# Dot products read token rows from SBUF, two PSUM banks go to turned keys, and the gate chain moves beside the projections

**Trace summary.** The page is one execution under the profiler, slowest core; times in us unless marked ns, Lnnn a source line. Parts: engine busy times, 40 slices in busy tenths (PEclk is TensorE's granted clock), DMA queues, the critical chain, the costliest instruction groups (busy, mean ns, idle before and its releaser), DMA issues. The chain is left out here.

```text
span 2608.8 us, 23477 instructions
## 1 busy us (share of the span) xinstructions
PE 2008.3 (77%) x7374; PEld 1022.1 (39%) x7374; DVE 1425.3 (55%) x3263; ACT 730.0 (28%) x1746; POOL 1375.1 (53%) x1415
## 2 busy tenths in 40 slices
PE   5979799587988667997858789776677777759666
PEld 4446467244444333555312245452122332317211
DVE  1024345477465732675854158757457777752764
ACT  1111212366666511331211125112123333311111
POOL 2021016676677733666775356747555555443774
PEclk9975699799999887898998889888889999977889
DMA  7131508887999998989999889998889999897897
GB/s 223 66 157 47 173 7 310 306 293 289 383 408 411 406 401 272 358 323 402 405 360 351 274 333 331 388 397 298 313 318 380 342 365 372 304 323 263 296 410 303
DMA packets 253891, 806.21 MB, mean 309 GB/s; under 512 B 41812, under 2 KB 46424, under 8 KB 244248
## 3 DMA queue, kind: packets, MB, share of 16 engines
q0 software_dynamic: 176496, 673.82, 67.9%
q1 hardware_dynamic: 77128, 130.89, 14.2%
q10 hardware_dynamic: 144, 0.00, 0.0%
HBM read 798.90 MB, written 14.04 MB: 312 GB/s over the span
## 5 line engine op out<-in xcount | busy, mean ns | idle before, releaser
L3147 PE MATMUL g_acc<-g_vrow,g_diag 128*128 128x512 f32 (+1 forms) x1552 | 828.3, 669 | 237.9 <-DMA g_vrow<-in_peer_v_dram,f_idx 102.7
L3018 POOL DMA_INDIRECT g_vrow<-in_peer_v_dram,f_idx x576 | 593.2, 1030 | 467.5 <-PE g_acc L3147 193.2
L3002 POOL DMA_INDIRECT f_u<-in_peer_u_dram,f_idx x576 | 571.0, 991 | 365.7 <-DVE g_dot L3083 231.5
L3083 DVE CUSTOM_DVE_ANT_0 f_u<-f_u,g_h_ps 128x1024 f32<-128x1024 f32 x576 | 685.9, 1213 | 138.6 <-DMA f_u<-in_peer_u_dram,f_idx 90.7
L3147 PEld LDWEIGHTS g_acc<-g_vrow,g_diag 128*128 128x128 f32 (+1 forms) x1552 | 283.2, 197 | 673.7 <-issue 499.5
L3060 DVE SCALAR_TENSOR_TENSOR x<-g_vrow,g_w,x 128x1024 f32<-128x1024 f32 x188 | 241.3, 1283 | 30.5 <-DMA g_vrow<-in_peer_v_dram,f_idx 22.7
L3044 DVE TENSOR_TENSOR g_w<-g_gelu,f_gate 128x4 f32<-128x4 f32 x144 | 27.2, 189 | 378.4 <-ACT g_gelu L3115 377.8
L1068 ACT ACTIVATE g_slab<-g_side 64x256 f32<-64x256 f32 x512 | 193.3, 378 | 120.5 <-PE g_side L1019 114.4
L3125 ACT ACTIVATE g_diag<-const,g_w 128x128 f32<-128x128 f32 (+1 forms) x388 | 135.5, 382 | 194.6 <-DVE g_w L3044 193.1
L1030 PE MATMUL g_side<-g_slab 128*128 128x512 f32 x256 | 144.4, 647 | 49.9 <-ACT g_slab L1068 49.8
L1170 PE MATMUL g_side<-g_slab 128*128 128x512 f32 (+3 forms) x288 | 128.3, 589 | 54.1 <-DMA g_slab<-in_nsa_w_in_dram 53.7
(11 more groups left out here) (402 smaller groups left out, 2385.9 us busy)
## 6 DMA issues: line engine op xcount, KB each, us to landing
g_slab<-in_nsa_w_in_dram SPq DMA_DIRECT2D x15, 2048.0 KB, 18.9
g_slab<-in_peer_w_q_dram SPq DMA_DIRECT2D x14, 2048.0 KB, 20.1
mp_w<-in_mlstm_w_in_dram SPq DMA_DIRECT2D x6, 2048.0 KB, 10.5
g_slab<-in_nsa_w_out_dram SPq DMA_DIRECT2D x6, 2048.0 KB, 12.0
f_u<-in_peer_u_dram,f_idx POOLq DMA_INDIRECT x576, 8.1
g_vrow<-in_peer_v_dram,f_idx POOLq DMA_INDIRECT x576, 8.0
g_slab<-in_state_win_kv_dram SPq DMA_DIRECT2D x8, 1024.0 KB, 8.4
out_win_s_dram<-in_state_win_kv_dram SPq DMA_DIRECT2D x1, 8128.0 KB
```

The lines of the kernel that those rows point to most:

```text
L3002: pool.indirect_dma_start(u[:, i % RU, :], None, u_table, bass.IndirectOffsetOnAxis(ap=idx[:, col:col + 1], axis=0), element_offset=layer ...
L3018: pool.indirect_dma_start(vrow[:, i % RV, :], None, v_table, bass.IndirectOffsetOnAxis(ap=idx[:, col:col + 1], axis=0), element_offset=lay ...
L3083: dve.tensor_tensor_reduce(row, row, h_ps[:], 1.0, 0.0, ALU.mult, ALU.add, dot[:, g % 2, k:k + 1]).then_inc(dotted, 1)
L3147: mm = pe.matmul(acc[0:n, a, :], diag[:, q % (2 * GRP), 0:n], vrow[:, i % RV, a * 512:a * 512 + 512], start=first and on_pe[i] == on_pe[GR ...
```

**Starting point.**

| What | Value |
|---|---|
| time of the profiled execution | 2610.63 us |
| its span | 2608.8 us |
| mean granted TensorE clock | 0.873 of full |
| busy: PE, DVE, POOL, ACT | 77%, 55%, 53%, 28% of the span |
| HBM traffic | 312 GB/s over the span |
| mLSTM stage after the projections | from 156 us to about 300 us |
| in it, the two matmuls per head that form the bias (L472, L474), full tiles | 12.6 and 12.7 us |
| weave | from about 400 us on |
| last routing indices written | 2446.75 us |
| 32-row output and query products of decode (L2243, L2260) | 16.2 and 37.4 us |
| VectorE waiting for the decode parts from DRAM (L2498) | 11.9 us |
| dot product with PSUM (L3083), mean | 1213 ns |
| sum of squares with both operands in SBUF (L905), median | 1219 ns |

**Computes.**

```python
def mlstm_mixer(h, c0, n0, m0, w_in, b_i, b_f, head_norm, w_out):
    proj = h @ w_in                       # q, k, v, o_gate, log_i, log_f
    ...
    b = jnp.cumsum(lfc, axis=1)
    a = b + m_prev[:, None, :]
    d = b[:, :, None, :] - b[:, None, :, :] + lic[:, None, :, :]   # causal
    m_t = jnp.maximum(a, jnp.max(d, axis=2))
    w_d = jnp.exp(d - m_t[:, :, None, :])
    s = jnp.einsum('bthd,bshd->btsh', qc, kc) * w_d
    ...
def compressed_branch(q, pos, kv, w1, b1, w2):     # cached rows: 8 sequences of 2048
    sub = kv.reshape(bsz, kv.shape[1] // CMP_STRIDE, CMP_STRIDE, 2, A_KV, A_DH)
    first = jnp.einsum('bnlcgd,cldh->bncgh', sub, w1[:, :CMP_STRIDE])
    ...
def peer_ffn(h, w_q, sub_keys, u_tab, v_tab):
    ...
    u = u_tab[expert]
    v = v_tab[expert]
    act = jax.nn.gelu(jnp.einsum('nd,nhkd->nhk', x, u), approximate=False)
    return jnp.einsum('nhk,nhkd->nd', (gate * act), v)
```

**Change tried.** The gate chain of the first tile (turned keys, seven products, their answers) is issued between the mLSTM projections; one PSUM bank goes to it and the projections keep seven. The per-head bias matmuls become two products of four heads each. `h_ps` is gone: the dot product reads `h` in SBUF, and its two banks (`more`) serve the cached rows (four banks in all) and the decode keys (two). Cached products run one beat pair later. Decode's weights get three buffers and earlier loads, and decode's later phases move back by 6 to 14 beats.

```diff
 # project_stage
-        acc = [st.ps(f"acc{i}", [P, 512]) for i in range(8)]
+        acc = [st.ps(f"acc{i}", [P, 512]) for i in range(banks)]
...
                     mm.then_inc(summed, 1)
+                    beside.pe(pe, q, stored)
+
+            @block.vector
+            def _(dve):
+                beside.dve(dve, stored)
...
+    TURN_AT, CHAIN_AT = 11, 14
+    WEIGHTS_AT = 18
+    def pe(self, pe, q, stored):
+        if q == self.TURN_AT:
+            pe.wait_ge(stored, self.KEYS_STORED)
+        if self.TURN_AT <= q < self.TURN_AT + NT:
+            self.turn(pe, q - self.TURN_AT)
+        if self.CHAIN_AT <= q < self.CHAIN_AT + self.GP:
+            self.product(pe, 0, q - self.CHAIN_AT)
...
 # mlstm_stage, TensorE and ScalarE
+                    def biases(t, half):
+                        n = TILES[t][1]
+                        if half == 0:
+                            pe.wait_ge(chain.spread_out, t + 1)
+                        if t or half:
+                            pe.wait_ge(weighed, MH * t + 4 * half)
+                        out = ps_i[0:n, 0:4 * n].rearrange("p (h i) -> p h i", h=4)
+                        pe.matmul(out, chain.ones[:, 0:n], chain.by_head[:, t % 2, 4 * half:4 * half + 4, 0:n], start=True,
+                                  stop=False)
+                        pe.matmul(out, M.ident[0:n, 0:n], mask[t][0:n, None, 0:n].to_broadcast([n, 4, n]), start=False,
+                                  stop=True).then_inc(biased, 1)
...
-                                      q_T[hb:hb + MDK, hp, t0:t0 + n], start=True, stop=True)
-                            pe.matmul(ps_s[u % 2][0:n, P:P + n], cm["sel_head"][:, h, 0:n], ntop_T[:, t, 0:n],
-                                      start=True, stop=False)
-                            pe.matmul(ps_s[u % 2][0:n, P:P + n], M.ident[0:n, 0:n], mask[t][0:n, 0:n],
-                                      start=False, stop=True).then_inc(scored, 1)
+                                      q_T[hb:hb + MDK, hp, t0:t0 + n], start=True, stop=True).then_inc(scored, 1)
...
 # CachedBlocks
-        self.bank = [S.bank[0], S.bank[3]]
+        self.bank = [S.bank[0], S.bank[3], *more]
...
-        if q >= 2:
-            pe.wait_ge(self.copied, q - 1)
+        if q >= 4:
+            pe.wait_ge(self.copied, q - 3)
...
-                if 0 < q <= CSTR * DEC_B:
-                    self.product(pe, q - 1)
+                if 1 < q <= CSTR * DEC_B + 1:
+                    self.product(pe, q - 2)
...
 # DecodeWork
-        self.MIX = self.PART0 + self.PB * len(PARTS) + 18
+        self.MIX = self.PART0 + self.PB * len(PARTS) + 24
...
-        self.RANK_D = self.ROUTE + 20
+        self.RANK_D = self.ROUTE + 28
...
-        self.w = proj.ring[1]
+        self.w = [place(at, [P, DC, WB]) for at in (3072, 7168, 11264)]
+        self.w_q = [self.w[2], self.w[0], self.w[1], self.w[2]]
...
+        self.turn_bank = [S.bank[0], more]
...
-        if e:
-            pe.wait_ge(self.copied[(e - 1) % 2], (e - 1) // 2 + 1)
+        if e >= 2:
+            pe.wait_ge(self.copied[e % 2], e // 2)
...
+        sp.wait_ge(self.summed, len(PARTS))
+        for a in range(2):
+            sp.dma_start(self.w[a], w_out[:, :, a * WB:(a + 1) * WB]).then_inc(S.w_in[a], 16)
+        sp.wait_ge(self.o_ready, 8)
+        save(2, 3, self.o[:, 7, :])
+        sp.dma_start(self.gain[0:NDEC], I["norm_ffn"][1].partition_broadcast(NDEC)).then_inc(S.gain_in, 16)
+        sp.dma_start(self.w_q[0], w_q[:, :, 0:WB]).then_inc(self.w_q_in, 16)
         sp.wait_ge(self.saved, 16 * 24)
         sp.dma_start(self.parts.rearrange("t b d -> t b d"), o_dec.rearrange("b t d -> t b d")).then_inc(self.loaded, 16)
-        for a in range(2):
-            sp.dma_start(self.w[:, a], w_out[:, :, a * WB:(a + 1) * WB]).then_inc(S.w_in[a], 16)
...
 # weave_stage, VectorE and ScalarE
-                            dve.wait_ge(h_copied, 2 * (s + 1))
-                        dve.tensor_tensor_reduce(row, row, h_ps[:], 1.0, 0.0, ALU.mult, ALU.add,
+                            dve.wait_ge(work.S.h_ready, (1, 2, 3, 5, 7, 9)[s])
...
+                        dve.tensor_tensor_reduce(row, row, h[:, t, :], 1.0, 0.0, ALU.mult, ALU.add,
                                                  dot[:, g % 2, k:k + 1]).then_inc(dotted, 1)
...
-                    if last and s + 1 < len(runs):
-                        copy_h(s + 1, g + 1)
```

More of the change, by code:

```diff
@@ L227, with project_stage @@
 WRING = 3
-def project_stage(nc, name, M, weight, jobs, gain, loads, keep):
+def project_stage(nc, name, M, weight, jobs, gain, loads, keep, banks, beside):
     w_view = weight.rearrange("(c p) n -> p c n", p=P)
@@ L281, in _ @@
                     pe.wait_ge(w_in[j % WRING], 16 * (j // WRING + 1))
-                    if q >= 8:
-                        pe.wait_ge(stored, q - 7)
+                    if q >= banks:
+                        pe.wait_ge(stored, q - banks + 1)
                     t0, nt = TILES[k] if kind != "T" else (0, 0)
@@ L299, in _ @@
                     act.wait_ge(summed, q + 1)
-                    src = acc[q % 8][:, 0:NTOK] if kind == "T" else acc[q % 8][0:TILES[k][1], 0:n]
+                    src = acc[q % banks][:, 0:NTOK] if kind == "T" else acc[q % banks][0:TILES[k][1], 0:n]
                     if len(place.shape) == 3:
@@ L305, in _, with __init__, turn, product @@
                     act.activation(place, src, func, scale=scale).then_inc(stored, 1)
+                    beside.act(act, q)
+class GateChain:
+    GP = 7
+    LOADS = 28
+    GATES_STORED = 11
+    KEYS_STORED = 8
+    TURN_AT, CHAIN_AT = 11, 14
+    WEIGHTS_AT = 18
+    def __init__(self, st, M, gates, bias, k_T, m_nat, m_T, loads_done):
+        self.M, self.gates, self.bias, self.k_T, self.m_nat, self.m_T = M, gates, bias, k_T, m_nat, m_T
+        self.loads_done = loads_done
+        self.kn = st.sb("kn", [P, NT, MH, MDK])
+        self.z = st.sb("z", [P, 4, NT, MH])
+        self.lf = st.sb("lf", [P, NT, MH])
+        self.li = st.sb("li", [P, NT, MH])
+        self.b_cum = st.sb("b_cum", [P, NT, MH])
+        self.g = st.sb("g", [P, NT, MH])
+        self.g_T = st.sb("g_T", [MH, NT, P])
+        self.top_T = st.sb("top_T", [MH, NT, P])
+        self.ntop_T = st.sb("ntop_T", [MH, NT, P])
+        self.ones = st.sb("ones", [MH, P])
+        self.top = st.sb("top", [P, NT, MH])
+        self.m_prev = st.sb("m_prev", [P, NT, MH])
+        self.m_all = st.sb("m_all", [P, NT, MH])
+        self.m_end = st.sb("m_end", [MH, NT, P])
+        self.zero_T = st.sb("zero_T", [MH, 1])
+        self.w_all = st.sb("w_all", [P, 3, NT, MH])
+        self.arg = st.sb("arg", [P, 3, NT, MH])
+        self.dec = st.sb("dec", [P, 5, MH])
+        self.ps = st.ps("ps_a", [P, 512])
+        (self.vec, self.sca, self.az_ready, self.l_ready, self.mm, self.cp, self.arg_ready, self.w_ready, self.kn_mm,
+         self.kn_cp, self.prep, self.biased, self.spread_out) = (st.sem(n) for n in (
+             "g_vec", "g_sca", "az_ready", "l_ready", "gate_mm", "gate_cp", "arg_ready", "w_ready", "kn_mm", "kn_cp",
+             "prep", "biased", "spread_out"))
+        self.tri = [M.c("tri"), M.c("tri"), M.c("tri_dec")]
+        self.last = [M.c("last"), M.c("last"), M.c("last_dec")]
+    def turn(self, pe, t):
+        t0, n = TILES[t]
+        if t:
+            pe.wait_ge(self.kn_cp, t)
+        for c in range(4):
+            mm = pe.transpose(self.ps[0:n, c * P:(c + 1) * P], self.k_T[:, c, t0:t0 + n], self.M.ident[:, :])
+        mm.then_inc(self.kn_mm, 1)
+    def product(self, pe, t, k):
+        n, ps, ident = TILES[t][1], self.ps, self.M.ident
+        pe.wait_ge(self.cp, self.GP * t + k + 1)
+        if k == 0:
+            if t == 0:
+                pe.wait_ge(self.kn_cp, NT)
+            mm = pe.matmul(ps[0:n, 0:MH], self.tri[t][0:n, 0:n], self.lf[0:n, t, :], start=True, stop=True)
+        elif k == 1:
+            mm = pe.transpose(ps[0:MH, 0:n], self.g[0:n, t, :], ident[0:n, 0:n])
+        elif k == 2:
+            mm = pe.transpose(ps[0:n, 0:MH], self.top_T[:, t, 0:n], ident[0:MH, 0:MH])
+        elif k == 3:
+            mm = pe.matmul(ps[0:n, 0:MH], self.last[t][0:n, 0:n], self.top[0:n, t, :], start=True, stop=True)
+        elif k == 4:
+            mm = pe.transpose(ps[0:MH, 0:n], self.m_all[0:n, t, :], ident[0:n, 0:n])
+        elif k == 5:
+            mm = pe.matmul(ps[0:n, 0:MH], self.last[t][0:n, 0:n], self.m_all[0:n, t, :], start=True, stop=True)
+        else:
+            pe.wait_ge(self.w_ready, t + 1)
+            if t < 2:
+                mm = pe.matmul(ps[:, 0:MH], self.M.c("last"), self.w_all[:, 0, t, :], start=True, stop=True)
+            else:
+                for b4 in range(4):
+                    mm = pe.matmul(ps[:, b4 * MH:(b4 + 1) * MH], self.M.c("last_state")[:, b4, :],
+                                   self.w_all[0:n, 0, t, :], start=True, stop=True)
+        mm.then_inc(self.mm, 1)
+    def pe(self, pe, q, stored):
[5 more added lines that the diff above has]
```

(168 more changed lines are left out.)

143 lines of the change are left out of this document (36 added, 107 removed).

**After the run.** The kernel now needs 1.3% more time.

The changed kernel takes 2647.25 us (median of 10 runs, 2637.78 to 2662.98) against 2611.51 us before (10 runs beside it). The ratio is 1.0127 with a 95% interval of 1.0092 to 1.0162: slower by 36 us.

What follows compares the result with a forecast made beforehand. Bounds: a chain, then TensorE in the mLSTM stage; gathered-row supply in the weave, GpSimd's issuing in its last 53 slots. Sum: -30 - 25 + 21 + 15 = -19 us, so 2599 us, range 2540 to 2660.

Steps and rivals of the forecast that it cites:

- The mechanism: Weave: dot with both operands in SBUF holds up GpSimd, about 0.4 us per all-SBUF operation; 21 us in 53 bound slots.
- the hiding: Other 523 weave slots: GpSimd's 833 us of idle time hides most of 209 us held up; 15 us come through.
- The gate chain and the bias products: mLSTM stage: about 19 us from the 22 us chain, some 10 us net from bias matmuls; together 30 us saved.
- The decode part: Decode loses its wait for parts and weights and the turn that waits for a copy: 25 us saved.
- Four banks for cached rows: Weave: four banks bring little, since the transfers already fill the DMA engines there.
- The way it named to the other side: Nearly every dot costs an issue 0.9 us; tail loses 48 us, crowded slots before it 50 more; about 2660 us.
- Moving work into TensorE's idle 22 us: mLSTM stage: the saving exceeds 30 us if TensorE, no longer idle there, keeps its clock.

**Why the prediction was wrong.**

**The main cause.** The dot product with both tensors in SBUF holds up GpSimd while it issues a gather, and in the stretches where GpSimd's issues set the pace most of it is lost. Put into the old kernel alone, this dot made it 76.6 us slower (2689.66 us against 2613.03). Put back to PSUM in the changed kernel, with the turned keys on fewer banks, it made that one 45.5 us faster (2601.76 us). An issue that starts beside a running dot takes 0.94 us when the dot reads PSUM and 1.54 us when it reads SBUF: it lasts until the dot has ended and 0.81 us more (270 of 283 issues, within 0.15 us). The page "SBUF — State Buffer" of the Trainium skill (section "SBUF: two separate sides") says that VectorE and GpSimd share a port pair under an exclusive lock, that a VectorE instruction with two SBUF inputs takes it against a GpSimd operation that reads SBUF, and that the other then waits for the whole instruction. The traces agree with the waiting, by the 0.81 us behind each dot's end; what the issue itself reads, no run here shows. VectorE's own longer time is not the cause: 37.4 us of extra VectorE work, which reads no second tensor, left the time at 2619.61 us against 2613.64.

**The mechanism was foreseen, its price was mis-sized: this step failed.** A slot of the weave issues one gather of `u` rows and one of `v` rows. The prediction gave the dot 36 us: 21 in the last 53 slots, where GpSimd sets the pace, and 15 in the other 523, on the ground that GpSimd is idle for 833 us there and most of 209 us of held-up time would hide. The 21 us came out: with this dot alone in the old kernel the last 53 slots lost 21.0 us, and the issues in them grew by 20.3 us. The 523 others lost about 52 us, not 15. The held-up time was not the fault: all issues together took 183.8 us more, where the prediction's 0.4 us for each of 576 dots makes 230. What failed was the hiding: of some 164 us held up in the 523 slots about a third came through, where the prediction let 15 of 209 through. An idle total over some 2200 us of weave says nothing of where it lies, and part of it is not slack: of the 833 us, 268.3 us were GpSimd's own gaps of about 0.30 us between two issues. In slots 64 to 144 GpSimd waited for readers 21.4 us in all, its issues grew by 35 us, and the stretch took 28 us more. Between slots 400 and 480, where GpSimd waited for readers 123 us before, the loss was 1.7 us.

**The gate chain and the bias products: right, a little high.** For moving the chain beside the projections and widening the bias products the forecast was 30 us; measured are 23.5 us at the first dot of the weave, and 23.1 us in the kernel with the dot back in PSUM. The bias products fell from 30.1 to 17.4 us of TensorE.

**The decode part: one half wrong.** The forecast was 25 us for the waits for parts and weights and for the turned keys. Earlier weights gave nothing: with the old loads put back the kernel took 2647.62 us against 2647.25. The loads now stand ahead of the last outputs' store, which took 21.0 us to land where it takes 4.4 with the old loads, so VectorE waited 25.3 us for the parts and not 11.5. What else moved, so that the two times come out even, is not shown. The second bank for decode keys probably gave what the changed kernel won between slots 400 and 480, 17.4 us, of which a kernel with one bank (and the dot in PSUM) shows nothing. In these slots TensorE's products of decode keys waited 35.7 us for copies before and 23.7 us in the changed kernel. The second bank was not tried by itself.

**Four banks for cached rows: more than little, and then spent.** The prediction put them at little, since the transfers already fill the DMA engines there. The changed kernel won 21.4 us between slots 0 and 48, where one with two banks (and the dot in PSUM) won 4.1. It was TensorE that had waited: in these slots its products of cached rows stood 19.4 us for copies of turned rows before, and stand 2.4 us now (`L1068` and `L1138` are the copies; the first line is of the kernel before, 402 to 618 us, the second of the changed one, 379 to 573 us):

```profile
L1030 PE MATMUL g_side<-g_slab 128*128 128x512 f32 x80 | 47.2, 673 | 19.4 <-ACT g_slab L1068 19.4
L1100 PE MATMUL g_side<-g_slab 128*128 128x512 f32 x80 | 42.4, 612 | 8.7 <-ACT g_cmp_v L1155 6.3 <-ACT g_slab L1138 2.4
```

So the banks most likely gave the difference; they were not tried by themselves. This work then leads into the stretch where GpSimd sets the pace, and from slot 48 to 144 the changed kernel lost 39.6 us.

**The sum.** The forecast was 19 us faster, and the kernel came out 36 us slower. The dot cost 76.6 us, and chain and decode weights gave 11.3. If the parts add up, some 30 us are left for the banks; that is a remainder and not a measurement. The forecast of 2599 us had the dot at less than half its price. The way it named to the other side, 2660 us, came nearer, but by luck: it had nearly every dot cost an issue its full 0.9 us and the last 53 slots lose 48 us, where, with the dot alone in the old kernel, a dot cost 0.32 us on average and those slots lost 21.

**What to carry to other kernels.**

Before a VectorE instruction's second input moves from PSUM to SBUF, see what GpSimd does beside it: find the all-SBUF instructions already in the trace, read how long the gather issues beside them take, and price the change by the slots in which GpSimd's idle time before an issue is ended only by its own issuing. Here the old kernel's trace had the rule: 135 issues began beside a fold of `v` rows into `x`, which reads two tensors from SBUF, and 128 of them lasted until its end and 0.81 us more, within 0.15 us. Idle time is slack only in the stretch where it lies: take it window by window and by what ended it, not as a total. A weight load moved ahead in a queue delays what is queued behind it, so look for the small store that the next step waits for.

**What the runs showed of the hardware.**

Two SBUF inputs on VectorE delay a GpSimd gather issue even when the result goes to PSUM: 1.30 us on average beside such a dot, 0.94 beside one that reads PSUM. The issue lasts until the dot has ended and 0.81 us more, wherever the result goes (270 of 283 issues with the result in SBUF, 370 of 373 with it in PSUM). So an issue that begins as the dot does loses about 1.05 us (1.99 against 0.94 in the rows of 2466 us), and one that begins near its end loses nothing.

It works the other way too, which was not expected. The timeline of the changed kernel (rows of VectorE and GpSimd) shows a dot that takes 2.27 us beside elementwise work of GpSimd, where its like take 1.22:

```profile
2472.36 1.45 POOL L1939 TENSOR_TENSOR g_slab<-g_slab 128x512 f32<-128x512 f32 x1
2472.62 0.08 DVE L3168 DVE_READ_ACCUMULATOR2_ANT g_dot<- 128x1 f32 x1
2472.62 2.27 DVE L3168 CUSTOM_DVE_ANT_0 f_u<-f_u,f_h 128x1024 f32<-128x1024 f32 x1
2473.89 1.58 POOL L1943 TENSOR_TENSOR g_slab<-g_slab 128x256 f32<-128x256 f32 x1
```

The dot begins 0.26 us after the GpSimd operation did and ends 1.08 us after that one's end. Of 576 dots 13 took more than 1.3 us in the changed kernel, each of them beside such elementwise work, and none did in the kernel before. A gather issue does not do this to a dot: with the SBUF dot alone in the old kernel, 358 dots began while an issue ran, and none took over 1.25 us.

Moving work into TensorE's idle 22 us did not keep its clock: the granted clock in the two stretches from 156 to 205 us was 0.65 and 0.50 of full before and 0.63 and 0.56 of full after, although TensorE was busy 16.03 of the first 22 us in place of 7.67; 0.50 is the lower of its two levels, 1.2 GHz.
